# Weight chunks in two half transfers, with a semaphore and a refill for each half

### What does this kernel compute?

```python
mod = silu(cond) @ w_mod + b_mod          # -> shift1, scale1, gate1, shift2, scale2, gate2
h   = x * (1 + scale1) + shift1
z   = h @ w_in                            # neighbourhood attention q,k,v; latent q and kv; rope key
o   = concat(attention_A(z), attention_B(z)) @ w_o
x   = layernorm(alpha * x + gate1 * o)
h2  = x * (1 + scale2) + shift2
gate, up = split(h2 @ w_gu)
x   = layernorm(alpha * x + gate2 * ((silu(gate) * up) @ w_down))
```

### What was edited?

Each chunk but `kr` comes as two transfers of 128 x 1024 (rows of 4 KB). The second half has a semaphore of its own per slot, `loaded1`, with its own count `NTH1`. The refill of a half of a slot waits for that half's count of `w_used`; after modulation and `raw` chunks both halves wait for the same count. ScalarE waits for each half before it copies it; the row sums and the `raw` products wait for both. The last chunk's special case goes.

```diff
+NTH1 = [sum(SLOT[i] == SLOT[n] and STREAM[i][1] != "kr" for i in range(n + 1)) for n in range(len(STREAM))]
...
+        loaded1 = [sem(f"loaded1_{i}") for i in range(SLOTS)]
...
-                if BEFORE[n] is not None:
-                    sp.wait_ge(*released[BEFORE[n]])
-                wide = 1024 if s[1] == "kr" else 2048
-                if n == len(STREAM) - 1:
-                    sp.dma_start(raw[:, SLOT[n], 0:1024], wstream[n][:, 0:1024]).then_inc(loaded[SLOT[n]], 16)
-                    sp.dma_start(raw[:, SLOT[n], 1024:2048], wstream[n][:, 1024:2048]).then_inc(last_half, 16)
-                    continue
-                sp.dma_start(raw[:, SLOT[n], 0:wide], wstream[n][:, 0:wide]).then_inc(loaded[SLOT[n]], 16)
+                for x in range(1 if s[1] == "kr" else 2):
+                    if BEFORE[n] is not None:
+                        sp.wait_ge(*released[BEFORE[n]][x])
+                    cols = slice(x * 1024, (x + 1) * 1024)
+                    sp.dma_start(raw[:, SLOT[n], cols], wstream[n][:, cols]).then_inc((loaded, loaded1)[x][SLOT[n]], 16)
                 if s in SUMS:
                     n_mod += 1
-                    released[n] = (mod_summed, n_mod)
+                    released[n] = [(mod_summed, n_mod)] * 2
                 elif s[0] == "w":
                     n_half += 2
-                    released[n] = (lo_ready if s[1] == "kr" else w_used, n_half)
+                    released[n] = [(lo_ready, n_half)] * 2 if s[1] == "kr" else [(w_used, n_half - 1), (w_used, n_half)]
                 else:
                     n_raw += 1
-                    released[n] = (raw_used, n_raw)
+                    released[n] = [(raw_used, n_raw)] * 2
...
-                    if x and n == len(STREAM) - 1:
-                        act.wait_ge(last_half, 16)
+                    if x and s[1] != "kr":
+                        act.wait_ge(loaded1[SLOT[n]], 16 * NTH1[n])
...
                 dve.wait_ge(loaded[SLOT[n]], 16 * NTH[n])
+                dve.wait_ge(loaded1[SLOT[n]], 16 * NTH1[n])
...
                 pe.wait_ge(loaded[SLOT[n]], 16 * NTH[n])
+                pe.wait_ge(loaded1[SLOT[n]], 16 * NTH1[n])
```

More of the change, by code:

```diff
@@ L449, in build @@
         dn_read, y_ready, y_out = (sem(n) for n in ("dn_read", "y_ready", "y_out"))
-        last_half = sem("last_half")
         def mod1_cols(g, what):
```

### What does the profiler show before the change?

The page is one execution under the profiler, slowest core; times in us unless marked ns, Lnnn a source line. Parts: engine busy times, 40 slices in busy tenths (PEclk is TensorE's granted clock), DMA queues, the critical chain, the costliest instruction groups (busy, mean ns, idle before and its releaser), DMA issues.

```text
span 935.6 us, 9800 instructions; the slowest of 8 cores (929.4 to 935.6 us)
## 1 busy us (share of the span) xinstructions
PE 815.5 (87%) x3728; PEld 653.6 (70%) x3728; DVE 755.5 (81%) x828; ACT 507.2 (54%) x627; POOL 16.1 (2%) x34
## 2 busy tenths in 40 slices
PE   3199889999978869875897999999999999999994
PEld 1087679877857669754686687887877777766784
DVE  2677777879697988889699888889977878788787
ACT  1242355245334333332666887777776776666663
POOL 1000000000120000000000000000000000000000
PEclk9999878878889977876688899999999999999998
DMA  8999999999999999999999999999999999999992
GB/s 277 343 335 340 327 344 335 337 340 337 339 327 331 327 335 307 341 342 346 331 338 338 330 343 339 344 337 338 345 338 332 344 344 338 333 341 342 336 331 86
DMA packets 44208, 307.75 MB, mean 329 GB/s; under 512 B 5569, under 2 KB 5713, under 8 KB 7425
## 3 DMA queue, kind: packets, MB, share of 16 engines
q1 hardware_dynamic: 41618, 298.35, 94.0%
q0 software_dynamic: 1904, 8.63, 3.1%
q10 hardware_dynamic: 640, 0.15, 0.1%
HBM read 305.73 MB, written 1.38 MB: 328 GB/s over the span
## 4 chain that ended last, share of the span: by engine, by line
PE 42%; DMA 34%; DVE 14%; ACT 7%; issue 3%; SPq 0%; ACTq 0%; DVEq 0%
DMA raw<-in_wstream 34%; PE banks L1244 10%; PE banks L1239 9%; PE banks L1240 9%; DVE raw L865 6%; DVE low L857 4%; ACT whi L649 4%; PE banks L1183 2%; PE banks L1184 1%; PE banks L1190 1%; PE banks L1159 1%; PE banks L1165 1%; PE banks L1160 1%; ACT xg L686 1%; PE banks L1422 1%
## 5 line engine op out<-in xcount | busy, mean ns | idle before, releaser
L857 DVE TENSOR_TENSOR low<-raw,whi 128x1024 fp32r<-128x1024 f32 x368 | 434.6, 1221 | 115.9 <-ACT whi L649 113.9
L649 ACT ACTIVATE whi<-raw 128x1024 fp32r<-128x1024 f32 x368 | 372.6, 1053 | 232.9 <-DMA raw<-in_wstream 209.2
L865 DVE SCALAR_TENSOR_TENSOR raw<-raw,condb 128x2048 f32<-128x2048 f32 x96 | 218.1, 2285 | 33.1 <-DMA raw<-in_wstream 21.8
L1239 PE MATMUL banks<-whi,h2h 128*128 128x512 f32 x352 | 143.3, 407 | 3.7 <-ACT whi L649 3.7
L1240 PE MATMUL banks<-whi,h2l 128*128 128x512 f32 x352 | 140.5, 399 | 0.0
L1244 PE MATMUL banks<-low,h2h 128*128 128x512 f32 x352 | 113.5, 404 | 0.6
L1159 PE MATMUL banks<-whi,hx 128*128 128x512 f32 x176 | 77.9, 443 | 14.1 <-ACT whi L649 14.1
L1239 PEld LDWEIGHTS banks<-whi,h2h 128*128 128x128 f32 x352 | 67.1, 191 | 22.4 <-ACT whi L649 6.2
L1244 PEld LDWEIGHTS banks<-low,h2h 128*128 128x128 f32 x352 | 65.8, 191 | 21.6 <-DVE low L857 6.8
L1240 PEld LDWEIGHTS banks<-whi,h2l 128*128 128x128 f32 x352 | 67.1, 191 | 14.7
L1160 PE MATMUL banks<-whi,hx 128*128 128x512 f32 x176 | 76.7, 436 | 0.0
(11 more groups left out here) (212 smaller groups left out, 1058.3 us busy)
## 6 DMA issues: line engine op xcount, KB each, us to landing
raw<-in_wstream SPq DMA_DIRECT2D x282, 1024.0 KB, 13.1
xg<-in_xkeys POOLq DMA_DIRECT2D x4, 1024.0 KB, 12.5
raw<-in_wstream SPq DMA_DIRECT2D x3, 512.0 KB, 11.2
rpbr<-in_rpb POOLq DMA_DIRECT2D x8, 136.0 KB, 8.4
xs<-in_xown POOLq DMA_DIRECT2D x1, 1024.0 KB, 11.5
out_y<-xs SPq DMA_DIRECT2D x4, 256.0 KB, 2.9
V<-in_vc POOLq DMA_DIRECT2D x1, 512.0 KB, 16.0
KTt<-in_kcT POOLq DMA_DIRECT2D x1, 512.0 KB, 10.9
```

Of the source, the lines that this page charges most:

```text
L649: A(whi[:, m % HALVES, :], raw[:, SLOT[n], x * 1024:(x + 1) * 1024], ACT.Copy).then_inc(hi_ready, 1)
L857: W.tensor_tensor(low_half(n, x), raw[:, SLOT[n], x * 1024:(x + 1) * 1024], whi[:, m % HALVES, :].bitcast(f32), ALU.subtract).then_inc(lo_ ...
L865: W.scalar_tensor_tensor(out=w, in0=w, scalar=1.0, in1=condb[:, :], op0=ALU.mult, op1=ALU.mult, accum_out=msum[:, 8 * g + i:8 * g + i + 1] ...
L1239: mm(out, xh[:, kb + kk, :], hi[:, w], start=first and kk == 0, stop=False)
```

### How fast was the old version?

| what | value |
|---|---|
| time, median of 3 | 938.32 us (937.99 to 939.48) |
| the profiled execution: its time, and the span of its slowest core | 937.37 us, 935.6 us |
| busy: PE, DVE, ACT | 815.5, 755.5, 507.2 us |
| bytes read from HBM | 305.73 MB, 328 GB/s over the span |
| GB/s in 520 to 700 us, in 700 to 915 us | 339, 337 |
| TensorE's granted clock in the same two stretches | 0.99, 1.00 |
| a weight transfer of 1 MB, issue to landing | 13.1 us (x282) |
| SyncE waiting for TensorE's release (L1244) | 388.6 us in 137 waits |
| SyncE waiting for the row sums' release (L865) | 291.7 us in 91 waits |
| ScalarE's first step waiting for the stream (L649) | 209.2 us in 129 waits |

### What did the forecast say?

The prediction took the weight stream on the DMA engines to bound the kernel: 938.3 us + 6.5 for completion packets - 2 for the deeper queue, data nearly unchanged, = 943 us, range 932 to 960 us.

### Faster or slower?

New time over old: 1.032, so slower.

The changed kernel takes 969.2 us (967.38 to 970.1) against 938.9 us (937.99 to 940.32) measured beside it: a ratio of 1.032, 95% interval 1.0306 to 1.0334, so some 30 us slower. The profiled execution's slowest core spans 965.6 us, where it was 935.6 us.

What follows compares the result with a forecast made beforehand.

Steps and rivals of the forecast that it cites:

- the weight stream bounds the kernel: Whole kernel: DMA engines at nine tenths in every slice but the first and last, while TensorE shows idle time.
- earlier refills and earlier starts lie off the path: Slot refills and ScalarE starts by halves: mostly lengthen a queue already about four chunks deep; the last chunk is halved already.
- estimated 2 us back from a deeper queue: Weight queue: refilling half a slot earlier deepens the queue and was estimated to save 2 us.
- The strongest way to the other side: Weight stream: 4 KB packets cost no more than half, small packets hide, refills close idle DMA time; about 932 us; faster 0.22.
- the data would cost nearly the same in 4 KB rows: Weight stream's 36,096 rows, each split in two: bracket 45 us more to 14 us less, taken as nearly unchanged.
- The completion packets, 6.5 us: Weight queue: 282 more transfers bring 16 small packets each, 4,512 at 23 ns over 16 engines, adding 6.5 us.

### Why was the prediction wrong, and where?

**The cause.** The loss of 30 us (938.9 to 969.2 us) is chiefly the price of more DMA packets on a DMA queue that was already saturated. With the rows cut to 4 KB alone, one transfer, one semaphore and whole-slot refills a chunk kept, the kernel took 961.2 us against 938.47 us: 22.7 us. With rows of 2 KB it took 1006.67 us, 68.2 us more. Both make 10.1 ns for each added packet on one of 16 engines. The other quarter comes with two transfers a chunk instead of one: at the same row size and the same waits the kernel took 970.71 against 961.2 us.

**That the weight stream bounds the kernel: right.** After the change the 16 DMA engines show the same busy share in 520 to 900 us (weight queue 99.4% and 99.3%) and 329 instead of 338 GB/s; the time follows.

**That earlier refills and earlier starts lie off the path: right.** With both undone, on the changed kernel, it took 970.71 us instead of 969.2 us, a ratio to the kernel before of 1.034 (1.0309 to 1.0372) beside 1.032 (1.0306 to 1.0334). The estimated 2 us back from a deeper queue, for which no row was given, can't be told from nothing. The strongest way to the other side, 932 us by closing the last idle hundredth of the DMA engines, came to nothing: the packets' price was not hidden.

**That the data would cost nearly the same in 4 KB rows: wrong, and this is the step that failed.** The prediction read the price of a 4 KB packet from two short stretches at the drained end, got 204 and 191 ns against 388 ns for 8 KB, and so had anything from 14 us less to 45 us more. The 191 ns is itself off: with the small packets taken off, as in the 204 ns, it is 187 ns, and the lower end some 30 us less. The prediction then set the term to zero, although the middle of its bracket as written was some 15 us, and ended its range at 960 us. The runs put 22.7 us in that place. The trace of the kernel before had the answer: its 384 4 KB packets have a median of 159 ns and its 8 KB packets one of 309 ns, 9 ns more for two than for one, and 36,096 x 9 ns / 16 = 20 us. Medians over a whole trace would have come close; shares of a few microseconds could not. Why the median comes so near the price (9 against 10.1 ns) is not shown.

**The completion packets, 6.5 us: the term was mis-sized, and it is not all that a transfer costs.** It took 23 ns for a small packet from a share rounded to 0.1%, in a queue whose 640 packets are of 242 bytes on average and take 18.9 ns in the trace. The weight queue's own 4-byte packets take 9 ns, so 4,512 of them on 16 engines are 2.5 us. Two transfers a chunk cost 9.5 us in all, 34 ns for each of the 282 added, but not evenly: by the traces of the kernels with 4 KB rows in two transfers and in one, each added transfer cost 53 to 84 ns in the first 70 MB of the weight stream and 12 to 20 ns from there to 290 MB, of which the completions are 9. What costs more in the first stretch was not found. In 20 to 220 us, about that stretch, GpSimd's DMA queue takes 5.7% of the engines' time, and in 520 to 900 us it moves nothing; that this is the reason is not shown. Distance in HBM is not it: with the halves of a row 557 KB apart and one transfer a chunk the kernel took 959.51 us. Two transfers also take the halves in another order, and no run tells this from their number. The forecast of a slower kernel rested on the completions, which are 2.5 of the 30 us, and missed the main cause, so that the direction came out right was in part luck.

The Trainium skill (DMA: Bandwidth & Descriptors, "Specifications") gives 512 bytes as the smallest transfer at line rate. By that rule rows of 4 KB, and of 2 KB, would move at the same rate; the measured 22.7 and 68.2 us decide against it for this saturated stream.

### What carries over to other kernels?

Where the DMA engines are busy throughout, count packets before cutting a transfer: here each added one cost 10.1 ns on one of 16 engines, whatever the piece (4 or 2 KB), and a finer hand-over of buffers gave nothing back that shows (970.71 us without it, 969.2 us with it), in a kernel whose weight queue held the engines 99.4% of the time in 520 to 900 us. Of the sizes tried, rows of 8 KB in transfers of 1 MB were the fastest. For a price of a few ns a packet, read the medians of single packets over a whole trace rather than shares of a few microseconds; the means came out a quarter too high (12.6 ns). And if the bracket of an uncertain term is -14 to +45 us, its middle belongs in the sum and its end in the range.

### What did the runs show of the hardware that was not expected?

- The price of a packet was the same at two sizes within the intervals: 10.1 ns (8.9 to 10.7) from 8 to 4 KB (22.7 us) and 10.1 ns (9.6 to 10.4) from 8 to 2 KB (68.2 us).
- Cutting a chunk across the partitions, 64 and 64 with rows of 8 KB, took 1227.5 to 1340.7 us against 938.47 us, much more than any cut of the rows; the mean 8 KB packet went from 384.0 to 499.9 ns. Two 512 KB transfers by columns, waited for and released together, took 970.71 us.
- Distance in HBM showed no cost: pieces of a row 557 KB apart took 959.51 us, pieces 256 bytes apart 961.2 us, 1.0226 and 1.0235 of the kernel before measured beside each.
- Cutting each 1 MB chunk in two transfers, at 4 KB rows, cost 53 to 84 ns a transfer in the first 70 MB of the weight stream and 12 to 20 ns after, by the traces; the whole kernel's 9.5 us (34 ns a transfer) do not show this. What differs in the first stretch was not found.
